# Two blocks of the second layer's modulation moved into the stretch between the layers, with the flag of the second pass loaded one step sooner

## What was changed

On TensorE, VectorE and ScalarE the register load of the flag is put ahead of the combine's last inputs; on SyncE its place is the same. In the second layer blocks 4 and 5 are computed right after the first layer's `second_pass` in place of 24 of the 30 filler products, and their transposes in place of the 8 later ones. SyncE loads block 4 into the weight ring behind the layer's first two pairs, and begins when the first read of y[0] has landed instead of when its addition has. ScalarE loads block 5 into two buffers of its own. In the first layer both blocks stay in the dense stage.

```diff
@@ constants and order of the stream @@
+SEAM_PAIRS = 2
...
+        if l:
+            add_pairs(["lo_pool"] * SEAM_PAIRS)
+            for half in range(2):
+                add_mod(l, MOD_TURNED[0], half)
+        add_pairs(["lo_pool"] * (PAIRS_DENSE - (SEAM_PAIRS if l else FIRST_PAIRS)))
...
-FILL_LAYER = (30, 8)
+FILL_LAYER = 6
+SEAM_BANKS = (3, 4)
@@ all engines @@
-    def second_pass(eng, l, turn):
+    def load_flag(eng, l):
 
         eng.wait_ge(sem("flag_ready"), at("flag_ready", l, 1))
-        over = eng.value_load(flag[0:1, 0:1], min_val=0, max_val=1)
+        return eng.value_load(flag[0:1, 0:1], min_val=0, max_val=1)
+
+    def second_pass(eng, l, turn, over):
+
         with eng.If(over > 0):
@@ sync_program @@
             if l:
-                sp.wait_ge(sem(PARTS_IN[0]), at(PARTS_IN[0], l - 1, PER[PARTS_IN[0]]))
+                sp.wait_ge(sem(PARTS_IN[0]), at(PARTS_IN[0], l - 1, PER[PARTS_IN[0]] - 16))
...
+                    if l and p == DENSE0[l] + SEAM_PAIRS:
+                        for part in range(2):
+                            load_mod(l, MOD_TURNED[0], part)
@@ tensor_program @@
             if l:
-                spin(FILL_LAYER[0], 6)
+                pe.wait_ge(sem("comb_done"), at("comb_done", l - 1, SEAM_BANKS[0] + 1))
+                for n in MOD_TURNED:
+                    for half in range(2):
+                        mod_part((l, MOD_TURNED), n, half, SEAM_BANKS[0])
+                spin(FILL_LAYER, 6)
             norm_round(0, R_NORM1, 0)
             norm_round(0, R_NORM1, 1)
             if l:
-                spin(FILL_LAYER[1], 4)
+                pe.wait_ge(sem("comb_done"), at("comb_done", l - 1, SEAM_BANKS[1] + 1))
+                turn_set((l, MOD_TURNED), SEAM_BANKS[1])
...
+                    if l and u == 1:
+                        pe.wait_ge(sem("gate_done"), 2 * l + 1)
...
+                elif l and p in (63, 64, 65, 67):
+                    return
...
+            over = load_flag(pe, l)
             pe.wait_ge(sem("pickT_ready"), at("pickT_ready", l, 2))
             for u in range(2 * NT):
                 if u < 2:
                     pe.wait_ge(sem("out_ready"), at("out_ready", l, 2 + u))
                 combine(u, 0)
                 combine(u, 1)
-            second_pass(pe, l, turn)
+            second_pass(pe, l, turn, over)
@@ scalar_program: no loads of blocks 4 and 5 and no mod_row of them in the dense stage when l is 1 @@
...
                                scale=slot_gate[:, k:k + 1]).then_inc(sem("out_hi"), 1)
+                if half == 0:
+                    over = load_flag(act, l)
+                elif l + 1 < DEPTH:
+                    own_load(l + 1, MOD_TURNED[1])
@@ vector_program @@
             norm_cols(0, R_NORM1)
+            if l:
+                gate_columns(l, 0, SEAM_BANKS[1])
...
-            gate_columns(l, 0, 0)
+            if l == 0:
+                gate_columns(l, 0, 0)
...
             last_lo(0)
+            over = load_flag(dve, l)
             last_lo(1)
...
                 front_rms(l + 1, 2).then_inc(sem("rms_ready"), 1)
+                dve.wait_ge(sem("mod_used"), MOD_COUNT[l + 1, MOD_TURNED[1], 1])
+                dve.wait_ge(sem("set_acc"), SETS.index((l + 1, MOD_TURNED)) - 1)
+                dve.tensor_copy(modrow[:, SETS.index((l + 1, MOD_TURNED)) % 2, :], ps[:, SEAM_BANKS[0], :]
+                                ).then_inc(sem("modrow_done"), 1)
```

More of the change, by code:

```diff
@@ L86, in in_own_buffer @@
 def in_own_buffer(l, n, half):
+    if l and n == MOD_TURNED[0]:
+        return False
     return n not in MOD_FRONT or (n, half) in (MOD_AHEAD if l else FIRST_OWN)
@@ L111, in lay_stream @@
         dense.append((len(low) if l else 0, len(chunks)))
-        for d in range(PAIRS_DENSE - (FIRST_PAIRS if l == 0 else 0)):
-            add_pairs(["lo_pool"])
+        if l:
[3 more added lines that the diff above has]
+        add_pairs(["lo_pool"] * (PAIRS_DENSE - (SEAM_PAIRS if l else FIRST_PAIRS)))
         for b in beside_router(l):
@@ L130 @@
 for _l in range(DEPTH):
-    BLOCKS += [(_l, n) for n in MOD_DENSE + MOD_TURNED] + beside_router(_l)
+    BLOCKS += [(_l, n) for n in (MOD_TURNED + MOD_DENSE if _l else MOD_DENSE + MOD_TURNED)] + beside_router(_l)
 MOD_COUNT = {(l, n, half): 2 * i + half + 1 for i, (l, n) in enumerate(BLOCKS) for half in range(2)}
@@ L143, in own_slot @@
     if n in MOD_LAST:
-        return ((2, 2 * l + 2), (3, 3 * l + 2), (7, l + 1), (8, 2 * l + 1))[2 * (n - MOD_LAST[0]) + half]
+        return ((2, l + 2), (3, 2 * l + 2), (7, 2 * l + 1), (8, 2 * l + 1))[2 * (n - MOD_LAST[0]) + half]
+    if l and n == MOD_TURNED[1]:
+        return ((9, 3), (7, 2))[half]
     if n in MOD_DENSE:
@@ L147, in own_slot, with own_sem @@
     return (half, 5 * l + 5) if n == MOD_TURNED[0] else (2 + half, (2 + half) * l + 1)
+def own_sem(slot):
+    return f"own_landed{4 if slot == 9 else slot}"
 CS_AT = 6
@@ L154 @@
 for _l in range(DEPTH):
-    SETS += [(_l, MOD_DENSE), (_l, MOD_TURNED), (_l, MOD_LAST)] + ([(_l + 1, MOD_FRONT)] if _l + 1 < DEPTH else [])
+    SETS += [(_l, n) for n in ((MOD_TURNED, MOD_DENSE) if _l else (MOD_DENSE, MOD_TURNED)) + (MOD_LAST,)] + ([(_l + 1, MOD_FRONT)] if _l + 1 < DEPTH else [])
 assert PAIRS_EXPERT % RING_MOE == 0 and PAIRS_EXPERT % RAW == 0 and PAIRS_DENSE % 2 == 0
@@ L289, in build @@
     own += [place(f"own{4 + i}", [P, 4, W], F32, r_qk + 8192 * i) for i in range(3)]
-    own += [place("own7", [P, 4, W], F32, wl_at + 4 * RING * 2 * W), place("own8", [P, 4, W], F32, r_vv + 4096)]
+    own += [place("own7", [P, 4, W], F32, wl_at + 4 * RING * 2 * W), place("own8", [P, 4, W], F32, r_vv + 4096),
+            place("own9", [P, 4, W], F32, h_at)]
     junk2 = place("junk2", [P, 2, W], F32, r_z + 8192)
@@ L529, in sync_program @@
                                  w_mod[bass.ds(half * W, 4 * P), n * W:(n + 1) * W].rearrange("(k p) n -> p k n", p=P)
-                                 ).then_inc(sem(f"own_landed{slot}"), 16)
+                                 ).then_inc(sem(own_sem(slot)), 16)
                 else:
@@ L610, in turn @@
                                  ).then_inc(sem(f"over_dma{l}"), 16)
-            second_pass(sp, l, turn)
+            second_pass(sp, l, turn, load_flag(sp, l))
         for t in range(NT):
@@ L652, in mod_part @@
                 slot, count = own_slot(l, n, half)
-                pe.wait_ge(sem(f"own_landed{slot}"), 16 * count)
+                pe.wait_ge(sem(own_sem(slot)), 16 * count)
                 w = own[slot]
@@ L1345, in own_reload, with gate_bias @@
             own_load(l, n)
+        def gate_bias(l, i):
+            n = GATES[2 * i]
+            act.dma_start(bcol[:, i, :, :],
+                          io["b_mod"][l, n * W:(n + 2) * W].rearrange("(n p c) -> p n c", p=P, c=4)
+                          ).then_inc(sem("bcol_in"), 16)
         def gates_out(l, i):
@@ L1352, in gates_out @@
                               ).then_inc(sem("gate_dma"), 16)
+            if l + 1 < DEPTH:
+                gate_bias(l + 1, i)
         def gates_in(l, i):
@@ L1704, in scalar_program @@
                     act.wait_ge(sem("pair_used"), use_end(l, AFTER - 1))
-                    own_load(l, 4)
+                    if l == 0:
+                        own_load(l, 4)
                 copy_a(h, 0)
@@ L1720, in scalar_program @@
             act.wait_ge(sem("kv_out"), at("kv_out", l, 32))
[L1721 to L1726, removed]
+            if l == 0:
+                gate_bias(0, 0)
+                gate_bias(0, 1)
+                own_load(l, 5)
             n = PAIRS_W_IN + ATT_PAIRS
@@ L1732, in scalar_program @@
             hi_to(n + 5)
-            mod_row((l, MOD_TURNED), 6)
+            if l == 0:
+                mod_row((l, MOD_TURNED), 6)
             own_load(l, 10)
@@ L1953, in turn @@
                                ).then_inc(over_act, 1)
-            second_pass(act, l, turn)
+            second_pass(act, l, turn, over)
         act.wait_ge(sem("kv_out"), at("kv_out", DEPTH - 1, 32))
@@ L2091, in gate_columns @@
             link(dve.tensor_reduce(gcol[:, i, :, :, :].rearrange("p b g c -> p c (b g)"), strips(bank)[:, :, 0:4, :], AX.X, ALU.add))
-            dve.wait_ge(sem("bcol_in"), 32 * (l + 1))
+            dve.wait_ge(sem("bcol_in"), 48 + 16 * i if l else 32)
             dve.tensor_tensor(gcol[:, i, :, :, :], gcol[:, i, :, :, :], bcol[:, i, :, :].unsqueeze(2).to_broadcast([P, 2, 2, 4]), ALU.add
@@ L2745, in vector_program @@
             dve.wait_ge(sem("x_ready"), at("x_ready", l, 1))
-            second_pass(dve, l, turn)
+            second_pass(dve, l, turn, over)
             if l + 1 < DEPTH:
```

## What the kernel has to compute

```python
mod_ctx = (jax.nn.silu(c_ctx) @ w_mod[l] + b_mod[l])[None, None, :]
mod_lat = (jax.nn.silu(c) @ w_mod[l] + b_mod[l])[:, None, :]
...
shift1, scale1, gate1, shift2, scale2, gate2 = jnp.split(mod, 6, axis=-1)
h = rms_norm(x, lp['norm1_w']) * (1 + scale1) + shift1
z = h @ lp['w_in']
...
merged = (gs[:, :, 0] * (y_a @ lp['w_br_a']) + gs[:, :, 1] * (y_b @ lp['w_br_b'])
          + gs[:, :, 2] * (y_c @ lp['w_br_c']))
x = x + gate1 * (merged @ lp['w_out'])
h2 = rms_norm(x, lp['norm2_w']) * (1 + scale2) + shift2
y = grouped_moe(h2.reshape(B * L, D), router_w, router_b, ...)   # 16 experts, top 2 of one group
x = x + gate2 * y.reshape(B, L, D)
```

## Baseline

| what | value |
|---|---|
| median of 3 runs | 1579.29 us |
| profiled execution, its own time | 1582.07 us |
| its span | 1580.3 us |
| PE busy | 1530.4 us, 97% |
| DVE busy | 1058.4 us, 67% |
| ACT busy | 912.7 us, 58% |
| POOL busy | 522.1 us, 33% |
| chain of waits, TensorE's share | 60% |
| chain of waits, DMA's share | 18% |
| DMA | 384.39 MB, mean 243 GB/s |

### One profiled run, no edit

How to read it: one execution, slowest core, us unless ns; L and a number is a source line. 1 busy time by engine, 2 the same in 40 slices (tenths; PEclk the granted TensorE clock), 3 DMA queues, 4 the chain that set the end, 5 groups by cost and what they waited for, 6 DMA issues and landing times.

```text
span 1580.3 us, 21280 instructions
## 1 busy us (share of the span) xinstructions
PE 1530.4 (97%) x7701; PEld 1223.3 (77%) x7701; DVE 1058.4 (67%) x1406; ACT 912.7 (58%) x1275; POOL 522.1 (33%) x263
## 2 busy tenths in 40 slices
PE   6999999999999999999999999999999999999998
PEld 4678878877867788888776788778877777888886
DVE  2327576673357899999942367576534679999897
ACT  3344445444345788888754353445442568888884
POOL 1445554445522211111134456434454131111101
PEclk9999999999999999999999999999999999999999
DMA  9775443347475999999986653433483279999998
GB/s 358 251 239 181 125 131 88 99 130 253 168 237 209 375 381 368 364 372 375 345 261 207 197 177 115 131 94 91 154 289 116 82 273 379 376 374 365 369 372 257
DMA packets 156917, 384.39 MB, mean 243 GB/s; under 512 B 23967, under 2 KB 29665, under 8 KB 156308
## 3 DMA queue, kind: packets, MB, share of 16 engines
q1 hardware_dynamic: 117120, 314.06, 56.9%
q10 hardware_dynamic: 29108, 51.27, 9.2%
q0 software_dynamic: 10592, 17.78, 3.7%
HBM read 380.88 MB, written 27.96 MB: 259 GB/s over the span
## 4 chain that ended last, share of the span: by engine, by line
PE 60%; DMA 18%; DVE 12%; ACT 4%; issue 4%; POOL 0%; SPq 0%; ACTq 0%; DVEq 0%
PE ps L627 47%; DVE wxl L2529 8%; DMA raw<-w_e_up 7%; DMA raw<-w_e_down 7%; PE ps L636 4%; ACT wxh L1834 3%; PE ps L661 3%; PE ps L932 2%; DMA raw<-w_e_gate 1%; DMA own<-w_mod 1%; PE ps L960 1%; PE ps L641 1%; PE ps L1229 1%; DMA raw<-w_mod 1%; PE ps L1216 1%
## 5 line engine op out<-in xcount | busy, mean ns | idle before, releaser
L1964 POOL TENSOR_TENSOR wl<-raw,wh 128x1024 fp32r<-128x1024 f32 x168 | 415.1, 2475 | 485.9 <-ACT wh L1312 469.2
L2529 DVE TENSOR_TENSOR wxl<-raw,wxh 128x1024 fp32r<-128x1024 f32 x384 | 455.9, 1221 | 50.0 <-ACT wxh L1834 46.5
L1834 ACT ACTIVATE wxh<-raw 128x1024 fp32r<-128x1024 f32 x384 | 401.7, 1059 | 100.0 <-DMA raw<-w_e_gate 42.2
L627 PE MATMUL ps<-wxh,xeT 128*128 128x512 f32 x1024 | 339.5, 397 | 6.4 <-DVE wxl L2529 6.1
L627 PE MATMUL ps<-wh,hTh 128*128 128x512 f32 x720 | 292.0, 406 | 4.5 <-DVE hTl L2141 2.1
L1312 ACT ACTIVATE wh<-raw 128x1024 fp32r<-128x1024 f32 x168 | 176.7, 1055 | 207.1 <-PE ps L627 189.9
L627 PE MATMUL ps<-wh,hTl 128*128 128x512 f32 x720 | 282.7, 393 | 0.0
L627 PE MATMUL ps<-wl,hTh 128*128 128x512 f32 x720 | 282.3, 392 | 0.0
L627 PEld LDWEIGHTS ps<-wxh,xeT 128*128 128x128 f32 x1024 | 192.6, 188 | 50.5 <-DVE wxl L2529 6.4
L627 PE MATMUL ps<-wxl,xeT 128*128 128x512 f32 x512 | 199.5, 390 | 0.0
L627 PEld LDWEIGHTS ps<-wh,hTh 128*128 128x128 f32 x720 | 136.2, 189 | 44.1 <-issue 10.8
(11 more groups left out here) (299 smaller groups left out, 2118.3 us busy)
## 6 DMA issues: line engine op xcount, KB each, us to landing
raw<-w_e_gate SPq DMA_DIRECT2D x128, 512.0 KB, 6.5
raw<-w_e_up SPq DMA_DIRECT2D x128, 512.0 KB, 5.9
raw<-w_e_down SPq DMA_DIRECT2D x128, 512.0 KB, 5.6
raw<-w_in SPq DMA_DIRECT2D x120, 512.0 KB, 3.8
own<-w_mod ACTq DMA_DIRECT2D x37, 1024.0 KB, 8.0
raw<-w_mod SPq DMA_DIRECT2D x16, 512.0 KB, 7.0
raw<-w_br_b SPq DMA_DIRECT2D x16, 512.0 KB, 4.9
raw<-w_out SPq DMA_DIRECT2D x16, 512.0 KB, 3.8
```

Source lines behind the costliest of these rows:

```text
L627: ins = pe.matmul(out, act_hl[i], w_hl[j], start=start and n == 0, stop=stop and n == 2)
L1834: act.activation(wxh[:, q % RING_MOE, :, :], raw[:, place, :, :], ACT.Copy).then_inc(sem("hi_done"), 1)
L1964: pool.tensor_tensor(wl[:, p % RING, :, :], raw[:, PAIR_CHUNK[p] % RAW, :, :], wh[:, p % RING, :, :].bitcast(F32), ALU.subtract).then_inc( ...
L2529: dve.tensor_tensor(wxl[:, q % RING_MOE, :, :], raw[:, expert_chunk(l, 0, q)[0], :, :], wxh[:, q % RING_MOE, :, :].bitcast(F32), ALU.subtr ...
```

## Measured

The edit hardly moved the run time (+0.39%).

The changed kernel takes 1585.91 us (median of 20 runs, 1579.75 to 1592.65), the kernel before 1581.19 us (20 runs). The ratio of the two is 1.0039, 95% interval 1.0028 to 1.0050: 4.4 to 7.9 us slower, best estimate 0.0039 x 1581 = 6.2 us. The profiled execution of the changed kernel has a span of 1588.0 us, the one before 1580.3 us.

What follows compares the result with a forecast made beforehand. The prediction took TensorE to bound the kernel where the change acts, held between the layers first by the flag's load, then its filler. Seam -1.5, later stage -4.1 and end -0.3 sum to -5.9 us: 1573.4 us, range 1567.5 to 1579.5.

Steps and rivals of the forecast that it cites:

- 4.1 us of slack, nearly all of it usable: Second layer's dense stage: transposes of o start about 1158.6, o is normed at 1154.54, so TensorE can start 4.1 us sooner.
- This term of -4.1 us: Later dense stage: TensorE loses both blocks and their transposes, 4.35 us, of which 4.1 us was forecast as gain.
- The seam: Between the layers: worth up to 2.9 us, half taken off for the weights' fetch, so -1.5 us.
- ready for the next layer's transposes: Between the layers: TensorE ready at 809.0 after branch, blocks and six kept filler products, about when xn is.
- 1.5 us there, for the branch: Behind the combine between the layers: the branch alone still costs about 1.5 of the 2.73 us TensorE stood.
- The two blocks: Between the layers: blocks 4 and 5 cost 1.92 + 1.93 = 3.85 us, as where they stood before.
- The prediction's bad case: Between the layers: earlier fetch slows y reads, block 5 lands late, seam grows 5 us, eats later gain: about 1580 us.
- The flags: Ahead of the combine: TensorE's flag load delays it about as much as it saves; on VectorE and ScalarE falls into waits.
- the forecast of -0.3 us for the end: End of the kernel: forecast as 0.3 us shorter.

## Review

### Why the prediction was wrong

The prediction said 1573.4 us, 5.9 us faster. The kernel became 6.2 us slower (ratio 1.0039, interval 1.0028 to 1.0050). In the profiled executions the part that the change touches grew by 3.53 us between the layers and 2.06 us in the dense stage, and fell by 0.56 us at the end.

**The main cause is GpSimd's work sliding into VectorE's in the second layer's attention.** With two blocks (4.35 us) gone from TensorE ahead of it, GpSimd computes its low parts sooner (the third by 2.7 us), and they now run through the three VectorE products that norm o, the attention's result. These took 3.86 us before and 8.23 us after, TensorE stood 4.92 us for them, and at the half clock that followed it lost another 2.3 us. One wait that keeps GpSimd from the third low part until o is normed, with no work taken away, gave 3.88 us for the products and 0.58 us for the stand; the ratio fell from 1.0039 to 1.0003, the stage from 400.74 to 393.86 us. That is nearly the whole slowdown; that the kernel is then level and not faster is the loss between the layers, told below. The Trainium skill says this of the port in "SBUF — State Buffer", section "Who interferes with whom": VectorE and GpSimd share one read port, and a VectorE instruction with two inputs in SBUF and a GpSimd instruction that reads SBUF block each other whole, in the order in which they come. The trace agrees: the three products have both inputs in SBUF; one takes 1.21 us alone, and the two that found a GpSimd product of about 2.4 us ahead of them took 3.36 and 3.41 us. In the kernel before, the one GpSimd product that met the norming came 0.08 us behind the last VectorE product, and it was the one held: 3.39 us instead of 2.40.

**The step that failed: "4.1 us of slack, nearly all of it usable".** The prediction took the time at which o is normed from the trace before (1154.54 us) and held it fixed while it moved TensorE forward by 4.35 us. But the removal moves GpSimd as well, and that moves the normed o: from 3.86 us after the start of the norming to 8.23 us. This term of -4.1 us measured +2.06. The saving is real once the collision is kept out: the dense stage was then 4.8 us shorter than before the change, more than the 4.1 us forecast. And with filler put back where the blocks had stood the kernel was 0.2% faster than the changed one (1.0016 against 1.0039) and the stage 4.3 us shorter, so the gain of the removal was given back whole.

**The seam, the stretch between the layers: -1.5 us forecast, +3.5 us measured.** The prediction had TensorE ready for the next layer's transposes 17.7 us after the start of the combine; it was ready after 24.0. The 6.3 us between them are these terms:

- The combine took 14.97 us instead of 10.92: a wait of 2.21 us for y[0], whose added read took 9.28 us instead of 5.25 at most, and 1.84 us for the lower clock behind it.
- TensorE then stood 2.6 us; the prediction put 1.5 us there, for the branch.
- The two blocks took 4.97 us instead of 3.85, as the clock had fallen to 0.54, near the lower of the two levels (1.2 GHz).

The prediction's bad case, that the earlier fetch slows the reads of y and block 5 lands late, was given little weight. Its first half came true: in the four kernels with the early fetch the read of y[0] took 8.50 to 9.28 us and TensorE waited 2.09 to 3.00 us for it. Its second half did not: in the changed kernel no block was late, as the first half of block 4 had landed (808.2 us) before the combine ended (808.81), and the rest before it was needed. The stand of 2.6 us ends 2.70 us after a 16 KB packet of instructions starts; in the kernel before and three others it is 2.57 to 2.72 us. With the blocks cut to a quarter of their bytes (three quarters of gate1's terms left out) and GpSimd's wait in place that packet started 3.1 us before the combine ended and the stand was gone; the seam was 25.15 us instead of 26.6 to 29.4, and the kernel 0.3% faster than with GpSimd's wait alone. With the fetch started as late as before, TensorE stood 7.42 + 1.91 us for block 4 and the kernel took 1.0055 times the time before. Neither of the two starts that were tried is good: the early one costs TensorE 2 to 3 us at y[0], the late one costs more at block 4. What the filler had done, besides filling, was to need nothing from memory.

**The clock was left out.** All stretches of before between the layers and at the end of attention have a granted clock of 1.00. In the changed kernel it was 0.59 behind a stand of 2.21 us, 0.54 behind one of 2.61 us and 0.57 behind one of 4.92 us. The prediction priced waits at their length; here each of the three took a second toll on the matmuls behind it. A stand does not always do so: it was 1.00 behind the 2.73 us in the kernel before, and behind 2.86 us in the kernel with filler put back. "TensorE: Matmul & The Clock Gate" in the Trainium skill, section "What's actually happening", says that the low clock is the default and that activity lifts it; the three low spells named here agree, since each follows a stand.

**The flags: about nothing forecast, a gain measured.** The prediction said that TensorE's load of the flag stands ahead of the combine and delays it about as much as it saves. With only the flags moved, the combine started right behind the experts' last product, the stand before the filler fell from 2.73 to 1.71 us, and the kernel ran at 0.9983 (0.9970 to 0.9996). The two stretches that show it, 1.01 us between the layers and 0.59 us at the end, add up to 1.6 us; the forecast of -0.3 us for the end had the right sign.

What stays open: why the read of y[0] slows when the fetch starts beside it although the blocks' bytes were cut to a quarter (8.50 us against 9.28; the two pairs of w_in ahead of the blocks were not cut), and what sets the start of the packet of instructions that ends the stand behind the combine. It came 0.1 us before the end of the combine in the changed kernel, 0.9 us before when only the flag moved, and 3.1 us before with light loads, where the DMA engines were almost idle; that it is code behind the jump, and that the traffic delays it, is inferred, as no run changed it alone. The seam scatters too: in three executions with the same code there (the changed kernel, the one with filler put back and the one with GpSimd's wait) it was 26.92, 26.61 and 29.40 us, the last with both blocks at the lower clock; what decides that was not tried.

### What to carry to other kernels

Slack read from a trace is that of one schedule. Before you spend it, ask what the removal sets free upstream: here a ring place came free sooner, a helper engine ran its queued work sooner, and that work hit the very instruction whose end was the limit. Where VectorE's products on the critical path have both inputs in SBUF, pin the GpSimd work that may slide into them with a wait on that product's semaphore; it cost one line and gave back 0.36%. And before real work replaces filler, ask what its loads run beside: filler needs no data, and the fetch that this work needs in time slowed a read that TensorE was waiting for.

### What the runs showed of the hardware that was not expected

- A VectorE product of 128x1024 float32 from SBUF took 1.21 us alone and 3.36 to 3.41 us with a GpSimd product ahead of it; GpSimd's, 2.40 us alone, took 3.21 us there and 3.39 us where it came second.
- A register load placed ahead of the combine on TensorE showed no gap at all in the matmuls (791.23 us is right behind the experts' last product), while the same load behind the combine had been part of 2.73 us of standing.
- In five kernels in which TensorE stood behind the combine with its data there, it went on 2.57 to 2.72 us after a 16 KB packet of instructions had started; where that packet started 3.1 us before the combine ended, it did not stand.
- A read of 512 KB with addition from GpSimd's queue took 8.50 to 9.28 us beside a fetch on SyncE's queue, and 5.2 to 7.3 us where that fetch waited for it.
- A stand of 2.21 us in the combine was followed by a granted clock of 0.59; with a stand of 1.27 us at the same place the clock stayed at 1.00 from 790 to 800 us. Stands of 2.73 and 2.86 us behind the combine, in the kernel before and in the one with filler put back, were followed by 1.00. With the blocks' products on a quarter of the partitions the clock fell to 0.62 over 806 to 812 us although TensorE did not stand ahead of them.
